# Rotary score products of two key blocks on 64 array rows each, and a reordered start and end of retention, in a two-layer trunk

## The edit

Four things are changed, all on data that stays the same.

1. Scores are issued for two key blocks at a time: two products without rotation, then both rotary products, one on partitions 0 to 63 and one on 64 to 127, each with 64 rows of contraction and into its own bank; on the diagonal the two masks follow. The pair for steps k+2 and k+3 is issued ahead of the values of an even k.
2. The rotary queries of a head are made on 64 partitions as before and are then copied by a DMA on the GpSimd queue to the other 64, where the zeros were. The zeros are no longer written.
3. The step 16 of retention becomes a routine of its own, with another order of scores, outputs, projections, norm and, on ScalarE, of the state's eviction and the sum of squares; VectorE's normalisation work for the next layer is placed elsewhere.
4. At the start only tiles 0 and 1 of x are loaded ahead; tiles 2 and 3 are loaded behind the `r_kt` transposes of steps 0 and 1. The loads of x and of weights wait for an earlier transfer than before.

```diff
--- before.py
+++ after.py
@@ -211,7 +211,7 @@
            'dve_rec', 'dve_v', 'dve_o',
            'pool_kt', 'pool_kr', 'pool_one', 'pool_t', 'pool_qr')
 DMA_SIGNALS = ('in_prm', 'in_misc', 'in_gtab', 'in_rmask', 'in_rope0', 'in_rope1', 'in_mrope', 'kt0', 'kt1', 'ut0', 'ut1',
-               'swap_k', 'swap_q', 'ot0', 'ot1', 'ot2', 'ot3')
+               'swap_k', 'swap_q', 'qc00', 'qc01', 'qc10', 'qc11', 'qc20', 'qc21', 'ot0', 'ot1', 'ot2', 'ot3')
 
 
 def weight_order():
@@ -757,37 +757,39 @@
 
         return m < 4 and (L == 0 or m >= 2)
 
+    def pe_ret_last(L):
+        ret_next[0] = 0
+        pe_ret_s(L, 15)
+        pe_ret_out(L, 15, 0)
+        for i in range(8):
+            pe_ret_y(L, 14, i)
+            if i in (1, 3, 5):
+                pe_ret_out(L, 15, i // 2 + 1)
+            if i == 5:
+                pe_norm_chunks(L + 1, 1, ret_take((L, 'norm', 1)))
+
     def pe_ret(L):
-        for m in range(17):
-            proj, a, y = m < 16, m - 1, m - 2
+        for m in range(16):
+            a, y = m - 1, m - 2
             att, out = m >= 1, m >= 2
             ret_next[0] = 0
-            if proj:
-                pe_ret_qk(L, m, 0, 0)
+            pe_ret_qk(L, m, 0, 0)
             if att:
                 pe_ret_s(L, a)
-            if proj:
-                pe_ret_qk(L, m, 0, 1)
+            pe_ret_qk(L, m, 0, 1)
             if ret_sums_here(L, m):
                 pe_ret_ssq(L, m, 3)
-            if proj:
-                pe_ret_qk(L, m, 1, 0)
-                pe_ret_qk(L, m, 1, 1)
-            if m == 16:
-                pe_ret_out(L, a, 0)
+            pe_ret_qk(L, m, 1, 0)
+            pe_ret_qk(L, m, 1, 1)
             for i in range(8):
-                if m < 16 and i % 2 == 0 and att:
+                if i % 2 == 0 and att:
                     pe_ret_out(L, a, i // 2)
-                if m == 16 and i in (0, 2, 4):
-                    pe_ret_out(L, a, i // 2 + 1)
                 if out:
                     pe_ret_y(L, y, i)
-                if proj:
-                    pe_ret_vg(L, m, i // 4, i % 4)
+                pe_ret_vg(L, m, i // 4, i % 4)
                 if m == 15 and i == 1:
                     pe_norm_chunks(L + 1, 0, ret_take((L, 'norm', 0)))
-                if m == 16 and i == 2:
-                    pe_norm_chunks(L + 1, 1, ret_take((L, 'norm', 1)))
+        pe_ret_last(L)
 
     def act_ret_gsq(L, a, c):
         act.wait_ge(*sig['pe_ro'].at((L, a, c)))
@@ -830,30 +832,32 @@
     def act_ret(L):
         if L == 0:
             act_squares(L, 0)
-        for m in range(17):
-            proj, a = m < 16, m - 1
+        for m in range(16):
+            a = m - 1
             for i in range(8):
+                if m == 15 and i == 2:
+                    act_rstd(L + 1, 0)
                 if i % 2 == 0 and m >= 1:
                     act_ret_gsq(L, a, i // 2)
                     act_ret_st(L, a, i // 2)
-                if proj and i < 4:
+                if i < 4:
                     act_ret_v(L, m, i)
-                if proj and i >= 4:
+                if i >= 4:
                     act_ret_g(L, m, i - 4)
                 if m >= 1 and 1 <= i <= 4 and ret_sums_here(L, m + 1):
                     act_squares(L, m + 1, range(2 * i - 2, 2 * i))
-                if m == 15 and i == 2:
-                    act_rstd(L + 1, 0)
                 if m == 15 and i >= 3:
                     act_squares(L + 1, 1, ((0, 1), (2,), (3,), (4,), (5,))[i - 3])
-                if m == 16 and i == 0:
-                    act_squares(L + 1, 1, (6, 7))
-                if m == 16 and i == 3:
-                    act_rstd(L + 1, 1)
             if m == 0 and ret_sums_here(L, 1):
                 act_squares(L, 1)
             if m == 14:
                 act_squares(L + 1, 0)
+        for c in range(4):
+            act_ret_st(L, 15, c)
+            act_ret_gsq(L, 15, c)
+            if c == 0:
+                act_squares(L + 1, 1, (6, 7))
+        act_rstd(L + 1, 1)
 
     def dve_ret_h(L, ti, cs):
 
@@ -944,19 +948,17 @@
         if L == 0:
             dve_ret_h(L, 0, range(8))
             dve_fold(L, 0)
-        for m in range(17):
-            proj, a, y = m < 16, m - 1, m - 2
+        for m in range(16):
+            a, y = m - 1, m - 2
             att, out = m >= 1, m >= 2
             if att:
                 dve_ret_p(L, a)
             if out and y % 4 == 0:
                 dve_ret_ro(L, y // 4, 'a')
-            if proj:
-                dve_ret_rope(L, m, 0)
+            dve_ret_rope(L, m, 0)
             if ret_sums_here(L, m):
                 dve_ret_ms(L, m)
-            if proj:
-                dve_ret_rope(L, m, 1)
+            dve_ret_rope(L, m, 1)
             if out and y % 4 == 0:
                 dve_ret_ro(L, y // 4, 'b')
             for i in range(8):
@@ -968,13 +970,16 @@
                     dve_ret_h(L, m + 1, range(i, i + 1))
                     if m >= 1 and i == 6:
                         dve_fold(L, m + 1)
-                if m == 15 and i >= 4:
-                    dve_norm(L + 1, 0, range(2 * i - 8, 2 * i - 6))
-                if m == 16 and i >= 5:
-                    dve_norm(L + 1, 1, range(2 * i - 10, 2 * i - 8))
+                if m == 15 and 3 <= i < 7:
+                    dve_norm(L + 1, 0, range(2 * i - 6, 2 * i - 4))
             if m == 0 and ret_sums_here(L, 1):
                 dve_fold(L, 1)
-        dve_norm(L + 1, 1, (6, 7))
+        dve_ret_p(L, 15)
+        for i in range(8):
+            dve_ret_x(L, 14, i)
+            if i % 2 == 1:
+                dve_ret_u(L, 15, i // 2)
+        dve_norm(L + 1, 1)
         for d in range(8):
             dve_ret_x(L, 15, d)
 
@@ -1217,28 +1222,38 @@
         free[b] = sig['dve_x'].at((L, G, it, d))
 
     def pe_mla_s(L, G, k):
-        it, hl, jb = steps[k]
-        p, head = hl // 2, hl % 2
-        n = G * NS + k
-        b = n % 3
-        c0 = max(jb * 128 - it * 512, 0)
-        diag = jb >= 4 * it
-        u = (G, it, p)
+
+        it, hl, _ = steps[k]
+        u = (G, it, hl // 2)
+        head = hl % 2
         slot = unit_number[u] % 3
-        take(b)
-        pe.wait_ge(*sig['dve_kn'].at((L, G, hl, jb // 4)))
-        pe.wait_ge(*sig['pool_kr'].at((L, jb // 4)))
-        pe.wait_ge(*sig['dve_qn'].at((L,) + u + (head,)))
+        pair = (k, k + 1)
+        jbs = [steps[j][2] for j in pair]
+        c0s = [max(jb * 128 - it * 512, 0) for jb in jbs]
+        ns = [G * NS + j for j in pair]
+        diag = jbs[0] >= 4 * it
+        for n, jb, c0 in zip(ns, jbs, c0s):
+            take(n % 3)
+            pe.wait_ge(*sig['dve_kn'].at((L, G, hl, jb // 4)))
+            pe.wait_ge(*sig['dve_qn'].at((L,) + u + (head,)))
+            te.matmul(psum[:, n % 3, 0:512 - c0], m_kn[:, hl, jb * 128:(jb + 1) * 128], m_qn[:, slot, head, c0:512],
+                      start=True, stop=False)
+        pe.wait_ge(*sig['pool_kr'].at((L, jbs[0] // 4)))
         pe.wait_ge(*sig['pool_qr'].at((L,) + u + (head,)))
-        te.matmul(psum[:, b, 0:512 - c0], m_kn[:, hl, jb * 128:(jb + 1) * 128], m_qn[:, slot, head, c0:512],
-                  start=True, stop=False)
-        mm = te.matmul(psum[:, b, 0:512 - c0], m_kr[:, jb * 128:(jb + 1) * 128], m_qr[:, slot, head, c0:512],
-                       start=False, stop=not diag)
+        pe.wait_ge(*sig['qc%d%d' % (slot, head)].at((L,) + u))
+        for half, (n, jb, c0) in enumerate(zip(ns, jbs, c0s)):
+            rows = slice(64 * half, 64 * half + 64)
+            mm = te.matmul(psum[:, n % 3, 0:512 - c0], m_kr[rows, jb * 128:(jb + 1) * 128],
+                           m_qr[rows, slot, head, c0:512], start=False, stop=not diag)
+            if not diag:
+                mm.then_inc(*pe_up('pe_s', (L, n)))
         if diag:
             pe.wait_ge(*sig['in_misc'].at('done'))
-            mm = te.matmul(psum[:, b, 0:64], identb[:], negmb[:, 0:64], start=False, stop=True)
-        mm.then_inc(*pe_up('pe_s', (L, n)))
-        free[b] = sig['act_p'].at((L, n))
+            for n in ns:
+                te.matmul(psum[:, n % 3, 0:64], identb[:], negmb[:, 0:64], start=False, stop=True
+                          ).then_inc(*pe_up('pe_s', (L, n)))
+        for n in ns:
+            free[n % 3] = sig['act_p'].at((L, n))
 
     def pe_mla_pv(L, G, k):
         it, hl, jb = steps[k]
@@ -1332,10 +1347,9 @@
         for G in range(2):
             pe_mla_kv(L, G)
             pe_mla_s(L, G, 0)
-            pe_mla_s(L, G, 1)
             for k in range(NS):
                 it, hl, jb = steps[k]
-                if k + 2 < NS:
+                if k % 2 == 0 and k + 2 < NS:
                     pe_mla_s(L, G, k + 2)
                 pe_mla_pv(L, G, k)
                 for kind, j in pieces(k):
@@ -1716,7 +1730,6 @@
         po.tensor_tensor(out=xg[:], in0=xg[:], in1=m_xs[:], op=ALU.add
                          ).then_inc(*sig['pool_t'].up((L,) + u + ('sum',)))
         pool.wait_ge(*sig['pool_t'].at((L,) + u + ('sum',)))
```

(26 more changed lines are left out.)

## What the kernel has to compute

```python
# D_MODEL 1024, BATCH 16, SEQ 2048, DEPTH 2, CHUNK 64; retention: 4 heads, dk 256, dv 512
# latent attention: 8 heads, nope 128 + rotary 64, v 128; FFN_DIM 2816
def retention_mixer(h, w_in, gn_gain, w_out):
    proj = h @ w_in
    q, k, v, g = jnp.split(proj, [H * dk, 2 * H * dk, 2 * H * dk + H * dv], axis=-1)
...
    def step(state, qkv):
        qc, kc, vc = qkv                                        # (B, H, C, d)
        scores = jnp.einsum('bhid,bhjd->bhij', qc, kc) * intra_decay
        inner = jnp.einsum('bhij,bhjv->bhiv', scores, vc)
        cross = jnp.einsum('bhid,bhdv->bhiv', qc * q_decay, state)
        state = state * chunk_decay + jnp.einsum('bhjd,bhjv->bhdv', kc * k_decay, vc)
        return state, inner + cross
...
    out = rms_norm(out, gn_gain).astype(h.dtype)              # per-head group RMS norm
    out = out.reshape(B, S, H * dv) * jax.nn.silu(g)          # swish output gate
    return out @ w_out


def mla_mixer(h, w_in, q_norm_g, w_qb, kv_norm_g, w_kvb, q_head_g, k_head_g, w_out):
...
    k_rope = jnp.broadcast_to(k_rope[:, :, None, :], (B, S, H, MLA_ROPE_DIM))  # shared rotary key
    k = jnp.concatenate([k_nope, k_rope], axis=-1)
    q = rms_norm(q, q_head_g)                                 # QK-norm per head
    k = rms_norm(k, k_head_g)
...
    for blk in range(S // Q_BLOCK):
        start, stop = blk * Q_BLOCK, (blk + 1) * Q_BLOCK
        # keys beyond `stop` belong to later chunks and are never read
        logits = jnp.einsum('bqhd,bkhd->bhqk', q[:, start:stop], k[:, :stop]).astype(jnp.float32)
        mask = chunk_id[None, :stop] <= chunk_id[start:stop, None]          # (Q_BLOCK, stop)
        logits = jnp.where(mask, logits, MASK_VALUE)
        p = jax.nn.softmax(logits, axis=-1).astype(v.dtype)
        outs.append(jnp.einsum('bhqk,bkhd->bqhd', p, v[:, :stop]))
    o = jnp.concatenate(outs, axis=1).reshape(B, S, H * MLA_V_DIM)
    return o @ w_out


def reference(x, ...):
    for i in range(DEPTH):
        # layer 0: retention, layer 1: latent attention; each followed by the gated FFN
        x = x + mixer_i(rms_norm(x, norm_i))
        x = x + conv_ffn(rms_norm(x, ffn_norm[i]), ffn_w_in[i], ffn_conv_w[i], ffn_conv_b[i], ffn_w_out[i])
    return x
```

## Baseline

| | value |
|---|---|
| time, median of 2 runs | 3786.41 us (3784.31 to 3788.51) |
| time of the profiled execution | 3782.61 us |
| its span, slowest core | 3781.1 us (cores 3774.9 to 3781.1) |
| mean granted TensorE clock of the cores | 0.994 to 0.995 |
| PE busy | 3637.2 us, 96% |
| VectorE / ScalarE / GpSimd busy | 1952.6 / 1564.6 / 601.0 us |
| PE's share of the chain that ended last | 87% |

### Profiler output for the unedited kernel

The page is one execution under the profiler, slowest core; times in us unless marked ns, Lnnn a source line. Parts: engine busy times, 40 slices in busy tenths (PEclk is TensorE's granted clock), DMA queues, the critical chain, the costliest instruction groups (busy, mean ns, idle before and its releaser), DMA issues.

```text
span 3781.1 us, 56880 instructions; the slowest of 8 cores (3774.9 to 3781.1 us)
## 1 busy us (share of the span) xinstructions
PE 3637.2 (96%) x19036; PEld 1718.6 (45%) x19036; DVE 1952.6 (52%) x2747; ACT 1564.6 (41%) x2381; POOL 601.0 (16%) x1006
## 2 busy tenths in 40 slices
PE   6999999999989999999999999899999899899999
PEld 2444444444435554444444444344444455544444
DVE  3555556545475545535445555454554646454452
ACT  3433342323267784323233333432233787832230
POOL 1211110000043220010111111100002423100100
PEclk8999999999999999999999999999999999999999
DMA  7433434354433223375464433343544222244643
GB/s 171 76 71 68 77 66 73 60 95 68 78 73 67 46 44 58 63 142 112 97 135 79 84 63 70 59 83 62 92 67 87 62 56 47 40 74 67 129 70 87
DMA packets 237320, 294.94 MB, mean 78 GB/s; under 512 B 150384, under 2 KB 150640, under 8 KB 237040
## 3 DMA queue, kind: packets, MB, share of 16 engines
q0 software_dynamic: 57024, 183.85, 29.3%
q1 hardware_dynamic: 180016, 107.45, 11.8%
HBM read 414.24 MB, written 16.78 MB: 114 GB/s over the span
## 4 chain that ended last, share of the span: by engine, by line
PE 87%; ACT 4%; issue 3%; DVE 3%; DMA 2%; SPq 1%; POOL 0%; ACTq 0%; DVEq 0%; POOLq 0%
PE psum L505 32%; PE psum L549 16%; PE psum L694 10%; PE psum L751 6%; PE psum L681 5%; PE psum L1256 3%; PE psum L1233 2%; PE psum L1235 2%; PE psum L1214 2%; PE psum L721 1%; PE psum L735 1%; PE psum L1196 1%; PE psum L1075 1%; ACT m_P L1479 1%; PE psum L725 1%
## 5 line engine op out<-in xcount | busy, mean ns | idle before, releaser
L505 PE MATMUL psum<-hT,ring 128*128 128x512 bf16 x5632 | 1217.8, 379 | 1.3 <-DVE xT L921 0.9
L505 PEld LDWEIGHTS psum<-hT,ring 128*128 128x128 bf16 x5632 | 551.0, 98 | 665.8 <-issue 2.4
L549 PE MATMUL psum<-f_u,ring 128*128 128x512 bf16 x2816 | 611.3, 379 | 0.0
L1790 POOL DMA_DIRECT2D ring<-wts x394 | 213.9, 545 | 2094.0 <-PE psum L505 1082.8
L694 PE MATMUL psum<-ring,hT 128*128 128x512 bf16 x2048 | 482.7, 380 | 6.2 <-ACT lnb L479 4.0
L549 PEld LDWEIGHTS psum<-f_u,ring 128*128 128x128 bf16 x2816 | 275.4, 98 | 331.8
L1479 ACT ACTIVATE m_P<-psum,m_rk 128x512 bf16<-128x512 f32 (+3 forms) x640 | 375.0, 624 | 93.4 <-PE psum L1235 37.4
L581 ACT ACTIVATE f_s<-f_c 128x1024 f32<-128x1024 f32 x176 | 185.9, 1056 | 515.3 <-DVE f_c L618 515.2
L576 ACT ACTIVATE f_c<-psum,prm_s 128x1024 f32<-128x1024 f32 x176 | 211.8, 1203 | 412.0 <-PE psum L505 412.0
L606 DVE SCALAR_TENSOR_TENSOR f_c<-psum,prm_s,f_c 128x1023 f32<-128x1023 f32 x176 | 225.7, 1282 | 247.6 <-ACT f_c L576 247.2
L622 DVE TENSOR_TENSOR f_u<-f_s,psum 128x1024 bf16<-128x1024 f32 x176 | 214.9, 1221 | 254.2 <-ACT f_s L581 254.2
(11 more groups left out here) (122 smaller groups left out, 3505.7 us busy)
## 6 DMA issues: line engine op xcount, KB each, us to landing
ring<-wts POOLq DMA_DIRECT2D x258, 512.0 KB, 5.7
ring<-wts POOLq DMA_DIRECT2D x128, 352.0 KB, 4.7
xT<-xin SPq DMA_DIRECT2D x32, 512.0 KB, 17.3
r_cs<-rrope SPq DMA_DIRECT2D x32, 512.0 KB, 4.9
xout<-xT SPq DMA_DIRECT2D x32, 512.0 KB, 6.1
m_rope<-mrope SPq DMA_DIRECT2D x24, 512.0 KB, 4.4
m_xs<-m_xg SPq DMA_DIRECT2D x64, 64.0 KB, 3.1
m_xs<-m_xgk SPq DMA_DIRECT2D x64, 64.0 KB, 2.0
```

The lines of the kernel that those rows point to most:

```text
L505: mm = te.matmul(psum[:, b, :], w[:, c, 128 - 128 * value:256 - 128 * value], hT[:, T * 2 + tt, c, :], start=c == 0, stop=c == 7)
L549: mm = te.matmul(psum[:, b, :], wo[kk // 11][:, kk % 11, :], f_u[:, kk, tt * 512:(tt + 1) * 512], start=kk == 0, stop=kk == NF - 1)
```

## Timing with the edit

The edit cost 0.6% of the run time.

The changed kernel takes 3808.51 us (median of 11 runs) against 3787.41 us (median of 10 runs of the kernel before). The ratio is 1.006, with a 95% interval of 1.0045 to 1.0074: slower by about 0.6%. In some runs the cores of one die, or of both, were granted a lower clock and took longer; the medians count all runs, the ratios leave those out. The forecast was 3751 us, in a range of 3712 to 3798 us.

A forecast was written before the change was run, and what follows sets the result against it. The prediction took TensorE to bound the kernel nearly everywhere, with ScalarE close in attention. From 3786 us it took 21 for attention, 8 for the start and 6 for retention's end: 3751 us, 8 times in 10 between 3712 and 3798 us.

The forecast's parts named there:

- The step on waiting: In attention, issuing by pairs makes scores burstier for ScalarE and a pair's second score waits for an exponential: 8 us off.
- The step on the turn of the array: In attention, each of 320 pairs turns the array from 128 to 64 rows and back: 0.08 us a pair, 26 us.
- The saving itself: In attention, the halves of a pair run side by side, so rotary products take 62 instead of 117 us: 55 us saved.
- The copies of the queries: In attention, the copies have time, since queries are made two units ahead; no cost was taken off.
- The gains at the two ends of retention: Start: tiles 2 and 3 loaded behind the transposes, 8 us; end: state evicted first, about 3 us each time, 6 us.
- The rival that the prediction named: In attention, half-height products do not overlap and turns cost 104 us: about 3876 us; slower by over 2% was given 0.06.

The follow-up runs named there:

- pairs at full height: Changed kernel with scores still issued by pairs, but both rotary products on all 128 rows in turn, zeros kept, no copies: 1.0009 of the kernel before, span 3781.8 us.

## Review

### Why the prediction was wrong

The forecast was 3751 us, from three gains: 21 us in attention, 8 us at the start, 6 us at the end of retention. The kernel came out at 3808.5 us, 1.006 of its time before. The direction was wrong, because attention lost 58 us instead of gaining 21; the retention stages gained 36 us instead of 14.

**The main cause of the outcome is the order of the scores.** Spans of the slowest core are compared here: 3781.1 us before, 3803.2 us after. With the retention stages changed and attention left as before (scores for one key block at a time, called single blocks here) the kernel took 3744.9 us. The same matmuls, all on 128 rows, issued for two key blocks at a time, made it 3781.8 us: 36.9 us for the order alone. Turning the rotary products to 64 rows made it 3803.2 us: another 21.4 us. So the way from before to after goes 3781.1 - 36.2 + 36.9 + 21.4 = 3803.2 us.

**The step on waiting was mis-sized.** Scores are now made two at a time, in three banks of PSUM, and ScalarE's exponentials empty the banks. The prediction read ScalarE's 33.6 busy us out of 40 as room of some 15%, and took 8 us off for this burst of scores; the burst costs 36.9 us. The room was not free. With single blocks TensorE waits 26.5 us for exponentials in the whole kernel, only in front of the values; by pairs it waits 21.5 us there and 24.7 us more in front of the second score of a pair, whose bank is freed by the exponential three steps back. These lists count only the idle time beyond the modelled end of the product before. Counted from start to start, as time beyond the rate in gaps of over 0.1 us, the loss in front of the values goes from 45 to 35 us and 48 us are added in front of the second score: 37 us more, the size of the loss. The prediction named this wait and gave it no row. The other side shows the same: ScalarE's idle time before the exponentials is 91.6 us with single blocks, 133.3 us by pairs, and 154.0 us in the changed kernel, for 370 to 375 us of work. Each engine waits for the other in turn. Whether more banks would cure it, or two scores and two values in a row would cost it whatever the banks, stays open. A kernel by pairs with four score banks had almost no wait in front of the second score (6.4 us). But it took a bank from the projections for it, and that alone, with single blocks, cost 133 us and hid the rest.

**The step on the turn of the array was mis-sized too.** Each pair of rotary products takes the array from 128 rows to 64 and back. The prediction took 0.08 us for this in each of 320 pairs, 26 us against 55 us saved. In the changed kernel a turn costs 0.093 us on the way in (0.308 us from one product to the next, where 0.215 is the rate) and 0.102 us on the way out (0.318 after 0.216), so 0.195 us for a pair and 62 us in all, against the 55 us: about 7 us lost before any wait. That the turn has this price without any pairing was seen with single blocks and a 64-row rotary product: going to 64 rows and back 640 times added 88.9 us, and the wait for exponentials fell by 14.4 us beside it, as the turns filled it. The saving itself was right: the two halves start 3 ns apart and take the time of one. "TensorEngine Tiling (Array Packing)" of the Trainium skill, section Key Properties, says that tiles operate independently and that a change of tiling mode drains TensorE. The trace agrees with the first: 3 ns between the two starts. The 0.195 us for the two turns fit the second, but no run shows that a drain is their cause.

The remaining part of the 21.4 us is read, not isolated. In the changed kernel the granted clock stood at its lower level (1.2 GHz) for 26 us of the four spans of attention, as a mean of the cores, against 4 us with pairs at full height and 1 us before. 22 us at half the rate are worth up to 11 us, and with the 7 us above that is 18 us. More waiting is not it: from start to start TensorE loses 79 us in front of the values and of the second scores, outside the stretches at the lower level, against 83 us by pairs at full height. What lowered the clock was not tested. Most of the 26 us lie in the second span of attention of each sequence; in that of the first sequence TensorE is busy for 138.7 of 162.3 us, against 131.1 of 146.3 before.

**The copies of the queries were judged rightly.** The prediction said that they have time. With pairs at full height, the copies instead of the zeros changed the span by 1.2 us (the rotary part then counts twice, in as many products).

**The gains at the two ends of retention were real, and more than twice as large.** With attention as before the kernel took 0.990 of the time before (0.9878 to 0.9921), a gain of 36.2 us in the spans, not 14. That run has both ends changed; none has one alone, so what follows is read from the traces. The prediction summed only the waits that the list names. At the end of each retention it took 3 us, and the stretch from the last scores to the first product of the FFN went from 24.0 to 14.8 us: beside the one wait of 3.7 us for the state there were others of 1.6, 1.2 and 0.5 us, and a stretch in which eight output products took 3.08 us where eight take 1.89 us after; from 555 to 560 us the granted clock is 0.66, and the waits stand before and after it. At the start it took 8 us; the first output projection begins at 89.8 instead of 103.6 us, 13.8 us earlier on the slowest cores. The wait for the transposed keys (7.0 us) is gone, and in the first 100 us the mean granted clock is 0.97 instead of 0.88, a gain that no wait shows. In the second sequence retention became 13.0 us shorter, of which 9.2 us lie at its end; where the other 4 us come from stays open.

**The rival that the prediction named** had the products of a pair run one after the other and each turn cost the latency beyond the rate, 163 ns, for 3876 us. Its first part was wrong, as the products run at once. Its second was right in kind and too large, as a turn costs 0.10 us.

### What to carry to other kernels

An idle share of an engine is not room when two engines hand each other tiles: before work is issued in groups of two, count which buffer the second of the group needs and when it comes free, because the same matmuls in another order cost 36.9 us here. Row tiling (two products of 64 rows side by side) has to earn two turns of the array; by the prices measured here it should pay when many products run between them, which no run tried. With one product of each half in between, two turns of 0.1 us ate the 0.2 us that one 512-column product is worth, and on 256 and 128 columns the turns cost more than the products saved. When two changes go in together, run each alone: here a gain of 36 us was hidden under a loss of 58.

### What the runs showed of the hardware

The price of the turn was not expected in this form. It is nearly the same on the way in and out, 0.093 and 0.102 us, and does not depend on the width of the products. On the way in it is 0.148 instead of 0.055 us after a 128-column product and 0.308 instead of 0.215 after one of 512. On the way out, with single blocks and rotary products on 64 rows, it is 0.158 instead of 0.056 us after 128 columns and 0.318 instead of 0.216 after 512. The two 64-row products of a pair start 3 ns apart and their weight loads take 0.10 us together. The trace shows the weight load at a turn starting with its product, where at full height it starts 0.21 us ahead; its own duration, 0.098 us, is about the price. That suggests that a turn costs the weight load that is otherwise hidden; no run separates it from other causes.
